# A five-row ring, thirty rows to a loop pass and evenly dealt gathers in the expert stage of a streaming encoder

## The chip, the cores and the metric

The kernel runs on 1 core of one Trainium2 chip. The metric is device time of one execution in microseconds (us). It has five instruction streams: TensorE (PE, with its weight loads as PEld), VectorE (DVE), ScalarE (ACT), GpSimd (POOL) and SyncE (SP, which here issues loads). They order themselves by semaphores: an instruction adds to one, another stream waits until it holds a number.

## What is computed

One layer of a streaming encoder: an input projection, an RWKV-7 head group and a FoX attention group, an output projection and a LayerNorm, then a mixer over 16384 single-neuron experts ("PEER") and a last LayerNorm. The change touches the mixer alone. In the reference it is:

```python
def block(xt):                               # 256 prompt tokens, or 64 tokens of the running stream
    ...                                      # idx: per token and head the 16 chosen experts, gate: their weights
    act = jax.nn.gelu(jnp.einsum('thkd,td->thk', peer_u[idx], xt).astype(f32), approximate=False)
    return jnp.einsum('thk,thkd->td', (gate * act).astype(peer_v.dtype), peer_v[idx])
```

`peer_u` and `peer_v` have 16384 rows of 1024 numbers.

## The kernel before, in words

Tokens and experts. There are 320 tokens: 256 of the prompt (`TM`) and 64 of the running stream (`DEC`). The experts stand as 128 rows (`NI`) of 128. For the prompt tokens the kernel does not gather: it computes with all experts and a matrix of weights W that is zero where an expert was not chosen. For the 64 running tokens the second half (the product with `peer_v`) is done by gathering the chosen rows.

Two stages follow each other on PE. In **up**, each of the 128 rows of `peer_u` (four 128x256 quarters, loaded by SP into the four buffers `hraw`, two quarters in each) is split by ACT and POOL into a high and a low part (`hhiq`, `hlo`) and multiplied with the tokens in three matmuls for each of eight blocks. ACT makes the GELU; the values of the running tokens go through `gd` to a DRAM tensor `gsc`. In rows 44 to 107 of up PE also multiplies one-hot matrices (`oh`), from which DVE makes W; `s_grid` counts these, 64 in all.

In **down** (the function `down` on PE, ACT and DVE), each of the 128 rows of `peer_v` is one load `vraw` of 128x1024 numbers, 512 KB. For row e: ACT writes the high part of W's row (`Wh`, `down_w`), DVE the low part (`Wl`); ACT writes the high part of v (`vhi`, `down_v`), DVE the low part (`vlo`) over the raw row itself. PE then runs 8 blocks of three 128x128 by 128x256 matmuls (`three`: hi by Wh, hi by Wl, lo by Wh), 24 in all, and adds 1 to `s_down`. Every stream goes through its own instructions in order: ACT does, for row e, a wait for `s_down` of e-1, then `Wh` of row e, then a wait for the load, then `vhi` of row e+1. DVE does `Wl` of row e, then `vlo` of row e+1.

The ring. Row e lies in slot e % 4 (`RING` is 4, `VRAW_AT` the addresses). SP reloads a slot when PE has done with it: the load of row e waits for `s_down` of e-3, so until row e-4 is done (lines 573 to 577). Rows 0 and 1 are loaded one after the other in the late part of up, behind the wait for `s_grid`; rows 2 and 3 in halves as the last `hraw` buffers, whose place they take, come free.

The gathers. For each of the 64 (head, choice) numbers n (`HD` is 64) POOL issues one indirect DMA of single numbers (`act_of`, tile `acts`, from `gsc`) and two that gather 128 rows of 512 numbers each into `vr` (`row_of`, line 708): one gathered row of 512 KB. There are four buffers `vr`; gather n waits until DVE is through with gather n-4 (by `s_ys`). DVE adds each gathered row, times `coef`, into `Ys` (`gathered`, line 2175). `coef` is made eight numbers at a time from `acts`. POOL first issues 8 `acts`, then for each n the two gathers and one `acts` eight ahead, and adds `H1s` once in eight. At the end PE multiplies `Ys` into the result in its last row.

The loops. On PE, ACT and DVE down is written out for rows 0 to 15 (`DFROM`), then runs a loop of 8 passes (`NB`) of 12 rows (`DPER`) and 8 gathered rows (`DGATH`): DVE takes a gathered row in two rows of three, from row 17 to row 111. Rows 112 to 127 are written out and have none.

Of the kernel before, what the change touches and what calls it, by code (L numbers as in the profile page):

```python
# [33 lines left out]
H, HD = 8, 64  # L34
# [52 lines left out]
N_ITEMS = I_WQ + 2 * PH  # L87
# [99 lines left out]
def build(nc, xT, cols, wbig, wf, w2a2, g2, keysT, ckT, cv, clf, s0T, uT, vE,  # L187
          yT, wkvo, ko, vpo, vso, lfo, sho):
    ctx = ExitStack()
    with ctx:  # L190
# [21 lines left out]
        def sem(name):  # L212
            return ctx.enter_context(nc.semaphore(name))
# [16 lines left out]
        hole_at = BASE + NK * TQ * 4  # L230
# [34 lines left out]
        vr = [mid.put(f"vr{i}", [P, D]) for i in range(4)]  # L265
# [4 lines left out]
        VRAW_AT = (hole_at + 4096, vraw1_at, ring_at, ring_at + 4096)  # L270
# [79 lines left out]
        for x, t in zip("bkv", (bN, kN, vN)):  # L350
# [93 lines left out]
        s_vraw = [sem(f"s_vraw{i}") for i in range(4)]  # L444
# [6 lines left out]
        s_vr, s_acts = [sem(f"s_vr{i}") for i in range(4)], sem("s_acts")  # L451
# [21 lines left out]
        def head(h):  # L473
            return h // 2, HD * (h % 2)

        def v_landed(e, k=0):

            return k * (16 * DPER // RING) + 16 * (e // RING + (1 if e % RING < 2 else 2))

        CHUNKS = (slice(0, CH), slice(CH, P))  # L480
        block = ctx.enter_context(nc.Block())
# [3 lines left out]
        def _(sp):  # L485
# [72 lines left out]
            with sp.Fori(1, last) as k:  # L558
                for q in range(4):
                    sp.wait_ge(s_up_mm, k * 8 + (2 * q - 6))  # L560
                    sp.dma_start(hraw[q][:], uT[bass.ds(k * 4 + q, 1)].rearrange("a p c -> (a p) c")).then_inc(s_hraw[q], 16)
            sp.wait_ge(s_grid, NGR)
            for q in range(2):
                sp.dma_start(vraw[q][:].rearrange("p (b c) -> p b c", b=2), vE[2 * q:2 * q + 2].rearrange("b p c -> p b c")).then_inc(s_vraw[q], 16)
            for k in range(last, 2 * NI // 4):
                for q in range(4):
                    sp.wait_ge(s_up_mm, k * 8 + 2 * q - 6)
                    sp.dma_start(hraw[q][:], uT[k * 4 + q]).then_inc(s_hraw[q], 16)
            for q in range(4):
                sp.wait_ge(s_up_mm, 4 * NI - 6 + 2 * q)  # L570
                half = slice(512 * (q % 2), 512 * (q % 2) + 512)
                sp.dma_start(vraw[2 + q // 2][:, half], vE[4 + q]).then_inc(s_vraw[2 + q // 2], 16)
            with sp.Fori(1, NI // RING) as k:
                for q in range(RING):
                    sp.wait_ge(s_down, k * RING + (q - 3))
                    sp.dma_start(vraw[q][:].rearrange("p (b c) -> p b c", b=2),
                                 vE[bass.ds(k * (2 * RING) + 2 * q, 2)].rearrange("b p c -> p b c")).then_inc(s_vraw[q], 16)
# [10 lines left out]
        def _(pool):  # L588
# [111 lines left out]
            def act_of(n):  # L700
                nc.gpsimd.indirect_dma_start(acts[:, n:n + 1], None, gsc.rearrange("e i (t o) -> (e i t) o", o=1),
                                             bass.IndirectOffsetOnAxis(aix[:, n:n + 1], 0)).then_inc(s_acts, 16)

            def row_of(n):
                if n >= 4:
                    pool.wait_ge(s_ys, n - 1)
                for x in range(2):
                    nc.gpsimd.indirect_dma_start(vr[n % 4][:, 512 * x:512 * x + 512], None, vE.rearrange("a p c -> (a p) c"),  # L708
                                                 bass.IndirectOffsetOnAxis(vix[x][:, n:n + 1], 0)).then_inc(s_vr[n % 4], 16)

            pool.wait_ge(s_ys, 1)
            own(nc.gpsimd.memset(fold[:], 0.0))
# [5 lines left out]
            for n in range(DGATH):  # L718
                act_of(n)
            pool.wait_ge(s_down, 1)  # L720
            nc.gpsimd.memset(ones2[:], 1.0 / D).then_inc(s_onesg, 1)
            for n in range(HD):
                row_of(n)
                if n % DGATH == DGATH - 5:
                    k = n // DGATH
                    nc.gpsimd.tensor_tensor(H1s[:, k, :], H1h[:, k, :].bitcast(F32), H1l[:, k, :].bitcast(F32),
                                            ALU.add).then_inc(s_h1s, 1)
# [12 lines left out]
        def _(act):  # L740
# [7 lines left out]
            def A(out, in_, f, **kw):  # L748
                return nc.scalar.activation(out, in_, f, **kw)  # L749
# [308 lines left out]
                A(Wh[s][:], W[:, bass.ds(e, 1), :].rearrange("p a t -> p (a t)"), ACT.Copy).then_inc(s_wh, 1)  # L1058

            def down_v(x, k=0):  # L1060
                act.wait_ge(s_vraw[x % RING], v_landed(x, k))
                A(vhi[x % HIR][:], vraw[x % RING][:], ACT.Copy).then_inc(s_vhi, 1)

            def down(x, k=0):
                act.wait_ge(s_down, k * DPER + (x - 1))
# [39 lines left out]
        def _(pe):  # L1105
# [492 lines left out]
            def down(x, k=0, start=False, stop=False):  # L1598
                e = k * DPER + x
                pe.wait_ge(s_wl, e + 1)  # L1600
                pe.wait_ge(s_vlo, e + 1)
                hi_, lo_ = vhi[x % HIR], vlo[x % RING]
# [34 lines left out]
        def _(dve):  # L1637
# [8 lines left out]
            def tt(out, a, b, op):  # L1646
                return v.tensor_tensor(out, a, b, op)  # L1647
# [524 lines left out]
            def gathered(k, y):  # L2172
                dve.wait_ge(s_vr[y % 4], k * (8 * DGATH) + 32 * (y // 4 + 1))
                dve.wait_ge(s_ys, k * DGATH + (y + 2))
                v.scalar_tensor_tensor(Ys[:], vr[y % 4][:], coef[:, bass.ds(k * DGATH + y, 1)], Ys[:], ALU.mult,  # L2175
                                       ALU.add).then_inc(s_ys, 1)
# [11 lines left out]
            v.memset(Ys[:], 0.0).then_inc(s_ys, 1)  # L2188
            for e in range(2, DFROM):
                down(e)  # L2190
            with dve.Fori(0, NB) as k:
                for x in range(DPER):
                    down(DFROM + x, k)
                    if x == 0:
                        dve.wait_ge(s_acts, k * (16 * DGATH) + 16 * DGATH)
                        now = bass.ds(k * DGATH, DGATH)
                        tt(coef[:, now], acts[:, now], gat[:, now], ALU.mult).then_inc(s_coef, 1)
                        dve.wait_ge(s_coef, k + 1)
# [90 lines left out]
```

## Time and profile before

| | us |
|---|---|
| median of 3 runs | 1345.61 |
| lowest and highest | 1343.24, 1345.77 |
| the profiled execution, its own time | 1342.14 |
| its span, first to last instruction | 1340.2 |
| busy in the span: PE, PEld | 1287.6, 1218.7 |
| busy in the span: DVE, ACT, POOL | 974.1, 657.0, 730.7 |

The span is what the trace covers; 1.9 us of the execution lie around it. All times below are counted from the span's start. PE is busy in 96% of the span, but the end of a matmul is modelled and overlaps the next, so the distance from one matmul's start to the next one's says more than its duration. Down runs on PE from 936.5 us to 1322.6 us.

### The profile page before, as it was taken

The numbers are of one execution on the slowest core, as the hardware profiler recorded it, in microseconds if no ns is written. First come the engines' busy times: TensorE is split into PE (matmuls) and PEld (weight loads), VectorE is DVE, ScalarE is ACT, GpSimd is POOL, SyncE is SP. The second block draws the span as 40 slices with busy tenths as digits, with TensorE's granted clock in tenths as the row PEclk, the third lists the DMA queues.
The fourth block names the chain that finished last, engine by engine and source line by source line (L and its number), as shares of the span: only waits on it lengthen the run. The fifth ranks groups of instructions, "written<-read, shape, count | busy, mean of one in ns | idle before, by whom it ended". The sixth has DMA issues, their size and how long they took to land.

```text
span 1340.2 us, 32966 instructions
## 1 busy us (share of the span) xinstructions
PE 1287.6 (96%) x11242; PEld 1218.7 (91%) x11242; DVE 974.1 (73%) x2112; ACT 657.0 (49%) x1454; POOL 730.7 (55%) x869
## 2 busy tenths in 40 slices
PE   8999999989999999999999999999999999999996
PEld 5977787779898999999999999999999999999995
DVE  6337778765599999478888888612578877877856
ACT  4665544323434666654444444456454444444453
POOL 6000011321455999876666666687647787877400
PEclk8999999999999999999999999999999999999999
DMA  4352220004232555544444444555778988888752
GB/s 146 121 155 63 77 71 4 3 11 157 95 111 65 152 144 148 159 136 128 128 125 126 129 128 124 157 152 157 241 237 270 287 286 284 284 287 298 260 182 80
DMA packets 114004, 206.65 MB, mean 154 GB/s; under 512 B 30426, under 2 KB 31978, under 8 KB 113738
## 3 DMA queue, kind: packets, MB, share of 16 engines
q1 hardware_dynamic: 83210, 167.83, 40.2%
q0 software_dynamic: 12288, 33.60, 8.2%
q10 hardware_dynamic: 18432, 4.20, 1.5%
q8 instruction: 50, 0.82, 0.3%
q14 instruction: 24, 0.20, 0.1%
HBM read 198.38 MB, written 7.17 MB: 153 GB/s over the span
## 4 chain that ended last, share of the span: by engine, by line
PE 48%; POOL 22%; issue 13%; DVE 7%; DMA 6%; ACT 3%; POOLq 1%; DVEq 0%; SPq 0%; ACTq 0%
POOL hlo L672 22%; PE PS L1125 12%; PE PS L1127 11%; PE PS L1126 11%; DMA vraw<-in_vE 6%; PE PS L1221 1%; DVE Ys L2175 1%; PE PS L1405 1%; PE PS L1407 1%; PE PS L1390 1%; POOLq L670 1%; ACT vhi L749 1%; DVE Wl L1647 1%; PE PS L1132 1%; PE PS L1120 1%
## 5 line engine op out<-in xcount | busy, mean ns | idle before, releaser
L672 POOL TENSOR_TENSOR hlo<-hraw,hhiq 128x256 fp32r<-128x256 f32 x512 | 394.7, 781 | 139.0 <-ACT hhiq L749 134.3
L1125 PE MATMUL PS<-H1h,hhiq 128*128 128x320 f32 x1024 | 340.9, 333 | 6.4 <-POOL hlo L672 6.1
L749 ACT ACTIVATE hhiq<-hraw 128x256 fp32r<-128x256 f32 x508 | 211.2, 418 | 239.2 <-PE PS L1127 201.8
L1127 PE MATMUL PS<-H1h,hlo 128*128 128x320 f32 x1024 | 316.5, 309 | 0.0
L1126 PE MATMUL PS<-H1l,hhiq 128*128 128x320 f32 x1024 | 315.3, 308 | 0.0
L1125 PE MATMUL PS<-Wh,vhi 128*128 128x256 f32 x1024 | 293.1, 286 | 11.8 <-DVE Wl L1647 11.1
L1127 PE MATMUL PS<-Wh,vlo 128*128 128x256 f32 x1024 | 289.0, 282 | 0.0
L1126 PE MATMUL PS<-Wl,vhi 128*128 128x256 f32 x1024 | 288.8, 282 | 0.0
L1647 DVE TENSOR_TENSOR vlo<-vraw,vhi 128x1024 fp32r<-128x1024 f32 x128 | 157.5, 1231 | 90.7 <-ACT vhi L749 90.4
L1125 PEld LDWEIGHTS PS<-Wh,vhi 128*128 128x128 f32 x1024 | 194.8, 190 | 17.5 <-DVE Wl L1647 17.2
L1125 PEld LDWEIGHTS PS<-H1h,hhiq 128*128 128x128 f32 x1024 | 193.4, 189 | 12.1 <-POOL hlo L672 7.7
L749 ACT ACTIVATE vhi<-vraw 128x1024 fp32r<-128x1024 f32 x128 | 135.6, 1059 | 125.8 <-DMA vraw<-in_vE 125.4
L1127 PEld LDWEIGHTS PS<-Wh,vlo 128*128 128x128 f32 x1024 | 194.5, 190 | 0.0
L1126 PEld LDWEIGHTS PS<-Wl,vhi 128*128 128x128 f32 x1024 | 194.5, 190 | 0.0
L1126 PEld LDWEIGHTS PS<-H1l,hhiq 128*128 128x128 f32 x1024 | 193.6, 189 | 0.0
L1127 PEld LDWEIGHTS PS<-H1h,hlo 128*128 128x128 f32 x1024 | 192.3, 188 | 0.0
L708 POOL DMA_INDIRECT vr<-in_vE,vix x128 | 153.3, 1198 | 63.4 <-issue 36.1
L2106 DVE TENSOR_SCALAR oh<-iotak,pair 128x128 f32<-128x128 f32 x256 | 103.8, 405 | 45.8 <-PE PS L1562 39.1
L1647 DVE TENSOR_TENSOR W<-PS,W 128x256 f32 (+3 forms) x148 | 78.1, 529 | 64.5 <-ACT gd L749 60.6
L2107 DVE TENSOR_SCALAR oh<-iotak,pair,pairg 128x128 f32<-128x128 f32 x256 | 114.9, 449 | 0.0
L1562 PE MATMUL PS<-oh 128*128 128x128 f32 x512 | 98.0, 273 | 0.0
L650 POOL COPY shs<-pb 128x2 f32<-128x2 f32 x14 | 3.7, 266 | 156.2 <-ACT pb L749 156.2
(350 smaller groups left out, 2295.8 us busy)
## 6 DMA issues: line engine op xcount, KB each, us to landing
hraw<-in_uT SPq DMA_DIRECT2D x256, 256.0 KB, 2.6
vraw<-in_vE SPq DMA_DIRECT2D x126, 512.0 KB, 4.4
wraw<-in_wbig SPq DMA_DIRECT2D x50, 512.0 KB, 3.7
gsc<-gd ACTq DMA_DIRECT2D x128, 32.0 KB, 2.6
vr<-in_vE,vix POOLq DMA_INDIRECT x128, 4.9
xin<-in_xT SPq DMA_DIRECT2D x4, 336.0 KB, 4.0
out_yT<-XF SPq DMA_DIRECT2D x8, 160.0 KB
ckx<-in_ckT SPq DMA_DIRECT2D x2, 512.0 KB, 7.4
```

What stands on the lines that cost most here:

```text
L670: pool.wait_ge(s_hhi2, c + 1)
L672: nc.gpsimd.tensor_tensor(hlo[q // 2 % 4][:, cols_], hraw[q // 2 % 4][:, cols_], hhiq[q % 4][:].bitcast(F32), ALU.subtract).then_inc(s_hlo ...
L708: nc.gpsimd.indirect_dma_start(vr[n % 4][:, 512 * x:512 * x + 512], None, vE.rearrange("a p c -> (a p) c"), bass.IndirectOffsetOnAxis(vix[ ...
L749: return nc.scalar.activation(out, in_, f, **kw)
L1120: ins = mm(PS[:, VAR_BANK, 0:S.shape[2]], c1[:], S[:, k, :], start=(k == 0), stop=(k == PAIRS[n][-1]))
L1125: mm(out, whi_, xhi, start=start, stop=False)
L1126: mm(out, whi_, xlo, start=False, stop=False)
L1127: return mm(out, wlo_, xhi, start=False, stop=stop)
L1562: ins = mm(PS[:, 4 + slot % 4, P * x:P * x + P], oh[:, o_, 0, :], oh[:, o_, 1, :], start=True, stop=True)
L1647: return v.tensor_tensor(out, a, b, op)
L2106: v.tensor_scalar(oh[:, o_, 0, :], iotak[:], pair1[:, t], None, ALU.is_equal)
L2107: ins = v.tensor_scalar(oh[:, o_, 1, :], iotak[:], pair2[:, t], pairg[:, t], ALU.is_equal, ALU.mult)
```

## The change

Five things are changed, all around down. Semaphore counts and addresses follow.

1. The ring has five slots. From row 8 on the load of row e waits until row e-5 is done, and the row lies in slot (e-3) % 5. The fifth slot is the place of the fourth `vr` buffer.
2. In up, SP loads rows 0 to 4 and row 7 of v one at a time, one behind each group of four `hraw` loads. Rows 2, 3 and 4 (`EARLY`) go to the places of the three remaining `vr` buffers, which are not in use yet. Rows 5 and 6 take the places of the last `hraw` buffers, each as one load.
3. `vr` has three buffers; gather n waits until DVE is through with gather n-3, and the first three until PE is through with rows 2, 3 and 4.
4. DVE takes a gathered row in rows 9, 10, 12, 13, 15, 16, 18 and 19 (`G_FIRST`), then in every second row of a loop of thirty rows and three passes (rows 21 to 109), then in 11 rows from 110 to 125 (`G_LAST`).
5. `acts` come in batches of 8, 15, 15, 15 and 11. While POOL issues the gathers of one batch it issues the `acts` of the next, two behind a gathered row as long as more are to come than rows are left: two for each of the first seven rows, and one for the eighth, in the first batch.

```diff
-RING, HIR = 4, 3
-DFROM, DPER, DGATH = 16, 12, 8
-NB = HD // DGATH
+RING, HIR = 5, 3
+DFROM, DPER, DGATH = 20, 30, 15
+NB = 3
+DEND = DFROM + NB * DPER
+EARLY = range(2, 5)
+VRING = 3
+G_FIRST = (9, 10, 12, 13, 15, 16, 18, 19)
+G_LAST = (110, 111, 113, 114, 116, 117, 119, 120, 122, 123, 125)
+G0 = len(G_FIRST)
+BATCH = [0, *range(G0, G0 + NB * DGATH + 1, DGATH), HD]
...
             sp.wait_ge(s_grid, NGR)
-            for q in range(2):
-                sp.dma_start(vraw[q][:].rearrange("p (b c) -> p b c", b=2), vE[2 * q:2 * q + 2].rearrange("b p c -> p b c")).then_inc(s_vraw[q], 16)
             for k in range(last, 2 * NI // 4):
                 for q in range(4):
                     sp.wait_ge(s_up_mm, k * 8 + 2 * q - 6)
                     sp.dma_start(hraw[q][:], uT[k * 4 + q]).then_inc(s_hraw[q], 16)
-            for q in range(4):
-                sp.wait_ge(s_up_mm, 4 * NI - 6 + 2 * q)
-                half = slice(512 * (q % 2), 512 * (q % 2) + 512)
-                sp.dma_start(vraw[2 + q // 2][:, half], vE[4 + q]).then_inc(s_vraw[2 + q // 2], 16)
-            with sp.Fori(1, NI // RING) as k:
+                e = k - last
+                if e < EARLY[0]:
+                    v_row(e, s_vraw[e])
+                elif e in EARLY:
+                    v_row(e, s_early[e - EARLY[0]])
+                elif e == EARLY[-1] + 1:
+                    v_row(7, s_vraw[4])
+            for e in (5, 6):
+                sp.wait_ge(s_up_mm, 4 * NI - 4 * (6 - e))
+                v_row(e, s_vraw[v_home(e)])
+            for e in range(8, 13):
+                sp.wait_ge(s_down, e - 7 if e < 10 else e - 4)
+                v_row(e, s_vraw[v_home(e)])
+            with sp.Fori(2, NI // RING) as k:
                 for q in range(RING):
-                    sp.wait_ge(s_down, k * RING + (q - 3))
+                    sp.wait_ge(s_down, k * RING + (q - 1))
...
             def row_of(n):
-                if n >= 4:
-                    pool.wait_ge(s_ys, n - 1)
+                if n >= VRING:
+                    pool.wait_ge(s_ys, n)
+                else:
+                    pool.wait_ge(s_down, EARLY[0] + n + 1)
...
-            for n in range(HD):
-                row_of(n)
...
-                if n + DGATH < HD:
-                    if n % DGATH == 0:
-                        pool.wait_ge(s_acts, 16 * (n + DGATH))
-                    act_of(n + DGATH)
+            for b in range(len(BATCH) - 1):
+                coming = list(range(BATCH[b + 1], BATCH[b + 2])) if b + 2 < len(BATCH) else []
+                for n in range(BATCH[b], BATCH[b + 1]):
+                    row_of(n)
...
+                    if n == BATCH[b] and coming:
+                        pool.wait_ge(s_acts, 16 * BATCH[b + 1])
+                    for _ in range(2 if len(coming) > BATCH[b + 1] - n else 1):
+                        if coming:
+                            act_of(coming.pop(0))
...
             for e in range(2, DFROM):
                 down(e)
+                if e == G_FIRST[0]:
+                    weights(0, G0, 1)
+                if e in G_FIRST:
+                    gathered(G_FIRST.index(e))
             with dve.Fori(0, NB) as k:
                 for x in range(DPER):
                     down(DFROM + x, k)
                     if x == 0:
...
-                    if x % 3:
-                        gathered(k, x // 3 * 2 + x % 3 - 1)
-            for e in range(DFROM + NB * DPER, NI):
+                        weights(G0, DGATH, 2, k)
+                    if x % 2:
+                        gathered(G0 + x // 2, k)
+            for e in range(DEND, NI):
                 down(e)
+                if e == G_LAST[0]:
+                    weights(HD - len(G_LAST), len(G_LAST), NB + 2)
+                if e in G_LAST:
+                    gathered(HD - len(G_LAST) + G_LAST.index(e))
```

## Rows read from the trace of the kernel before

**Rows 1.** Waits in down: engine, line, waited for, total us, times, longest.

```profile
ACT vhi L749 <- DMA vraw<-in_vE: 125.4, 117, 2.8
PEld PS L1125 <- DVE Wl L1647: 17.2, 27, 2.0
```

**Rows 2.** Timeline of PE: first matmul of down's rows 0, 112 and 126.

```profile
936.51 0.28 PE L1125 MATMUL PS<-Wh,vhi 128*128 128x256 f32 x1
...
1275.67 0.28 PE L1125 MATMUL PS<-Wh,vhi 128*128 128x256 f32 x1
...
1315.50 0.29 PE L1125 MATMUL PS<-Wh,vhi 128*128 128x256 f32 x1
```

**Rows 3.** Timeline of PE: a wait at 1098 us and the matmuls after it.

```profile
1098.43 0.39 PE L1125 MATMUL PS<-Wh,vhi 128*128 128x256 f32 x1 [1.82 <-DVE Wl L1647]
...
1099.99 0.41 PE L1127 MATMUL PS<-Wh,vlo 128*128 128x256 f32 x1
...
1102.98 0.32 PE L1126 MATMUL PS<-Wl,vhi 128*128 128x256 f32 x1
```

**Rows 4.** DMA from 1000 to 1250 us: queues, and issues with median us to landing.

```profile
q1 hardware_dynamic: 22295, 42.98, 49.8%
q0 software_dynamic: 10213, 28.23, 36.8%
...
vraw<-in_vE SPq DMA_DIRECT2D x82, 512.0 KB, 4.5
```

**Rows 5.** All loads of v: landing, minimum, median, maximum.

```profile
DMA to landing us min/median/max: 3.5/4.4/5.5
```

**Rows 6.** Groups of DVE and ACT, 1000 to 1250 us: busy us, mean ns, idle before.

```profile
L1647 DVE TENSOR_TENSOR vlo<-vraw,vhi 128x1024 fp32r<-128x1024 f32 x82 | 101.0, 1232 | 49.2 <-ACT vhi L749 48.8
L2175 DVE SCALAR_TENSOR_TENSOR Ys<-vr,coef,Ys 128x1024 f32<-128x1024 f32 x54 | 69.7, 1290 | 0.0
L1647 DVE TENSOR_TENSOR Wl<-W,Wh 128x256 fp32r<-128x256 f32 x82 | 39.3, 479 | 2.6 <-ACT Wh L749 1.5 <-DVE coef L1647 0.5
...
L749 ACT ACTIVATE vhi<-vraw 128x1024 fp32r<-128x1024 f32 x81 | 85.9, 1060 | 93.5 <-DMA vraw<-in_vE 93.5
```

**Rows 7.** Timeline of PE, ACT and DVE at the start of PE's row 2.

```profile
942.39 0.28 PE L1125 MATMUL PS<-Wh,vhi 128*128 128x256 f32 x1
...
942.59 0.42 ACT L749 ACTIVATE Wh<-W 128x256 fp32r<-128x256 f32 x1 [1.41 <-PE PS L1127]
...
943.04 0.43 DVE L1647 TENSOR_TENSOR Wl<-W,Wh 128x256 fp32r<-128x256 f32 x1 [0.56 <-ACT Wh L749]
```

**Rows 8.** Timeline of POOL: first gather, the first H1s addition, eleven DMA issues between.

```profile
952.65 0.95 POOL L708 DMA_INDIRECT vr<-in_vE,vix  x1 [0.17 <-issue]
...
967.41 0.90 POOL L726 TENSOR_TENSOR H1s<-H1h,H1l 128x320 f32<-128x320 f32 x1
```

**Rows 9.** Groups of POOL, 1000 to 1250 us: busy us, mean ns, idle before.

```profile
L708 POOL DMA_INDIRECT vr<-in_vE,vix x108 | 131.8, 1220 | 38.3 <-issue 31.4 <-DVE Ys L2175 6.9
L701 POOL DMA_INDIRECT acts<-gsc,aix x50 | 58.6, 1171 | 15.8 <-issue 13.0 <-DMA acts<-gsc,aix 2.4
```

**Rows 10.** Gathers issued from 950 to 970 us: landing, minimum, median, maximum.

```profile
DMA to landing us min/median/max: 4.1/4.4/5.0
```

**Rows 11.** Ys over the whole span: ns minimum, median, maximum, first and last start.

```profile
L2175 DVE SCALAR_TENSOR_TENSOR Ys<-vr,coef,Ys x64: 1271/1279/1900, 986.3 to 1273.2; 128x1024 f32<-128x1024 f32 x64
```

**Rows 12.** Timeline of up around the two loads of v at 864 us.

```profile
868.25 0.72 ACT L749 ACTIVATE hhiq<-hraw 128x256 fp32r<-128x256 f32 x2 [2.55 <-DMA hraw<-in_uT]
...
869.52 0.42 PE L1125 MATMUL PS<-H1h,hhiq 128*128 128x320 f32 x1 [0.76 <-POOL hlo L672]
...
872.95 0.41 PE L1125 MATMUL PS<-H1h,hhiq 128*128 128x320 f32 x1 [1.41 <-POOL hlo L672]
```

**Rows 13.** SP's loads of hraw from 880 to 925 us: first and last start.

```profile
L568 SPq DMA_DIRECT2D hraw<-in_uT x26: 327/328/328, 880.3 to 924.3; - x26
```

**Rows 14.** Instruction packets from 1000 to 1265 us: count, MB, share.

```profile
q8 instruction: 2, 0.03, 0.0%
```

More of the change, by code:

```diff
@@ L264, in build @@
         Ys = mid.put("Ys", [P, D])
-        vr = [mid.put(f"vr{i}", [P, D]) for i in range(4)]
+        early_at = mid.pos
+        vr = [mid.put(f"vr{i}", [P, D]) for i in range(VRING)]
+        mid.put("early_room", [P, D])
         vhi1_at = mid.pos
@@ L269, in build @@
         mid.put("vraw1_room", [P, D])
-        VRAW_AT = (hole_at + 4096, vraw1_at, ring_at, ring_at + 4096)
+        VRAW_AT = (hole_at + 4096, vraw1_at, ring_at, ring_at + 4096, early_at + 4096 * VRING,
+                   *(early_at + 4096 * i for i in range(len(EARLY))))
         vraw = [at(f"vraw{i}", [P, D], x) for i, x in enumerate(VRAW_AT)]
@@ L443, in build @@
             sem(x) for x in ("s_unit", "s_blank", "s_oh", "s_grid", "s_w", "s_gm"))
-        s_vraw = [sem(f"s_vraw{i}") for i in range(4)]
+        s_vraw = [sem(f"s_vraw{i}") for i in range(RING)]
         s_vhi, s_vlo, s_wh, s_wl, s_down = (sem(x) for x in ("s_vhi", "s_vlo", "s_wh", "s_wl", "s_down"))
@@ L450, in build @@
         X_DONE, GELUS_OUT = 16, 16 + 16 * NI // 4
-        s_vr, s_acts = [sem(f"s_vr{i}") for i in range(4)], sem("s_acts")
+        s_vr, s_acts = [sem(f"s_vr{i}") for i in range(VRING)], sem("s_acts")
+        s_early = s_raw[0:len(EARLY)]
+        EARLY_IN = [16 * sum(raw_slot(i) == q for i in range(N_ITEMS)) + 16 for q in range(len(EARLY))]
         s_ys, s_coef = sem("s_ys"), sem("s_coef")
@@ L474, in head, with v_home @@
             return h // 2, HD * (h % 2)
+        def v_home(e):
+            return e if e < EARLY[0] else RING + e - EARLY[0] if e in EARLY else (e - len(EARLY)) % RING
         def v_landed(e, k=0):
-            return k * (16 * DPER // RING) + 16 * (e // RING + (1 if e % RING < 2 else 2))
+            return k * (16 * DPER // RING) + 16 * (1 if e < EARLY[0] else (e - len(EARLY)) // RING + 1)
         CHUNKS = (slice(0, CH), slice(CH, P))
@@ L561, in _, with v_row @@
                     sp.dma_start(hraw[q][:], uT[bass.ds(k * 4 + q, 1)].rearrange("a p c -> (a p) c")).then_inc(s_hraw[q], 16)
+            def v_row(e, signal):
+                sp.dma_start(vraw[v_home(e)][:].rearrange("p (b c) -> p b c", b=2),
+                             vE[2 * e:2 * e + 2].rearrange("b p c -> p b c")).then_inc(signal, 16)
             sp.wait_ge(s_grid, NGR)
-            for q in range(2):
-                sp.dma_start(vraw[q][:].rearrange("p (b c) -> p b c", b=2), vE[2 * q:2 * q + 2].rearrange("b p c -> p b c")).then_inc(s_vraw[q], 16)
             for k in range(last, 2 * NI // 4):
@@ L717, in _ @@
                 pool.wait_ge(s_row[x], GELUS_OUT)
-            for n in range(DGATH):
+            for n in range(BATCH[1]):
                 act_of(n)
@@ L721, in _ @@
             nc.gpsimd.memset(ones2[:], 1.0 / D).then_inc(s_onesg, 1)
-            for n in range(HD):
-                row_of(n)
[L724 to L727, printed above, removed]
-                if n + DGATH < HD:
-                    if n % DGATH == 0:
-                        pool.wait_ge(s_acts, 16 * (n + DGATH))
-                    act_of(n + DGATH)
+            for b in range(len(BATCH) - 1):
+                coming = list(range(BATCH[b + 1], BATCH[b + 2])) if b + 2 < len(BATCH) else []
+                for n in range(BATCH[b], BATCH[b + 1]):
+                    row_of(n)
+                    if n % KT == 3:
+                        k = n // KT
+                        nc.gpsimd.tensor_tensor(H1s[:, k, :], H1h[:, k, :].bitcast(F32), H1l[:, k, :].bitcast(F32),
+                                                ALU.add).then_inc(s_h1s, 1)
+                    if n == BATCH[b] and coming:
[3 more added lines that the diff above has]
+                            act_of(coming.pop(0))
             for k in range(1, 4):
@@ L1060, in down_v @@
             def down_v(x, k=0):
-                act.wait_ge(s_vraw[x % RING], v_landed(x, k))
-                A(vhi[x % HIR][:], vraw[x % RING][:], ACT.Copy).then_inc(s_vhi, 1)
+                if x in EARLY:
+                    act.wait_ge(s_early[x - EARLY[0]], EARLY_IN[x - EARLY[0]])
+                else:
+                    act.wait_ge(s_vraw[v_home(x)], v_landed(x, k))
+                A(vhi[x % HIR][:], vraw[v_home(x)][:], ACT.Copy).then_inc(s_vhi, 1)
             def down(x, k=0):
@@ L1601, in down @@
                 pe.wait_ge(s_vlo, e + 1)
-                hi_, lo_ = vhi[x % HIR], vlo[x % RING]
+                hi_, lo_ = vhi[x % HIR], vlo[v_home(x)]
                 for j in range(KT):
@@ L1618, in _ @@
                     down(DFROM + x, k)
-            for e in range(DFROM + NB * DPER, NI - 1):
+            for e in range(DEND, NI - 1):
                 down(e)
@@ L2164, in down_v @@
                 dve.wait_ge(s_vhi, k * DPER + (x + 1))
-                tt(vlo[x % RING][:], vraw[x % RING][:], vhi[x % HIR][:].bitcast(F32), ALU.subtract).then_inc(s_vlo, 1)
+                tt(vlo[v_home(x)][:], vraw[v_home(x)][:], vhi[x % HIR][:].bitcast(F32), ALU.subtract).then_inc(s_vlo, 1)
             def down(x, k=0):
@@ L2170, in down, with gathered, weights @@
                     down_v(x + 1, k)
[L2172 to L2175, printed above, removed]
+            def gathered(n, k=0):
+                dve.wait_ge(s_vr[n % VRING], k * (32 * DGATH // VRING) + 32 * (n // VRING + 1))
+                dve.wait_ge(s_ys, k * DGATH + (n + 2))
+                v.scalar_tensor_tensor(Ys[:], vr[n % VRING][:], coef[:, bass.ds(k * DGATH + n, 1)], Ys[:], ALU.mult,
                                        ALU.add).then_inc(s_ys, 1)
+            def weights(a, n, b, k=0):
+                dve.wait_ge(s_acts, k * (16 * DGATH) + 16 * (a + n))
+                now = bass.ds(k * DGATH + a, n)
+                tt(coef[:, now], acts[:, now], gat[:, now], ALU.mult).then_inc(s_coef, 1)
+                dve.wait_ge(s_coef, k + b)
             for r in range(NGR - 1, NI - E0):
@@ L2194, in _ @@
                     if x == 0:
[L2195 to L2198, printed above, removed]
-                    if x % 3:
-                        gathered(k, x // 3 * 2 + x % 3 - 1)
-            for e in range(DFROM + NB * DPER, NI):
+                        weights(G0, DGATH, 2, k)
+                    if x % 2:
+                        gathered(G0 + x // 2, k)
+            for e in range(DEND, NI):
                 down(e)
+                if e == G_LAST[0]:
+                    weights(HD - len(G_LAST), len(G_LAST), NB + 2)
+                if e in G_LAST:
+                    gathered(HD - len(G_LAST) + G_LAST.index(e))
             dve.wait_ge(s_h1s, KT)
```

7 lines of the change are left out of this document (4 added, 3 removed).

## Prediction

> **What bounds the kernel now.** I read the waits of down first, then PE's row starts, then the DMA queues, then the two streams that could run late in the new order, DVE and POOL.
>
> The waits [rows 1] show a chain: ACT sits idle for a load of v before 117 of its `vhi` (125.4 us in all, 2.8 at most), and PE waits 27 times for `Wl`, which DVE writes only after the `vlo` and `Ys` queued ahead of it. Most of ACT's waiting costs nothing; what counts is where PE's rows come late. Rows 112 to 126, where nothing is gathered, give PE's floor: (1315.50 - 1275.67) / 14 = 2.845 us a row [rows 2]. From row 0 to row 126 PE took 1315.50 - 936.51 = 378.99 us, the floor is 126 x 2.845 = 358.5, so 20.5 us are lost. About 1.5 of them are a change of clock: after an idle 1.82 us the matmuls from 1099.99 to 1102.98 start 0.21 apart and not 0.12 (14 x 0.09, and the edges), the granted clock being at its lower level of 1.2 GHz for that time [rows 3].
>
> The cause is the load. Between 1000 and 1250 us the loads of v hold the DMA engines 49.8% and the gathers 36.8% of the time [rows 4], that is 0.498 x 250 / 82 = 1.52 us for a row of v and 0.368 x 250 / 54 = 1.70 us for a gathered row (two issues). At the floor the present mix needs 1.52 + 2/3 x 1.70 = 2.65 of every 2.845 us, 93%. A load lands 3.5 to 5.5 us after its issue, 4.4 in the median [rows 5]. It is issued when PE begins row e-3, and ACT would take it 0.6 us after PE begins row e-2: 3.4 us, less than the fastest load.
>
> **The change part by part.** Ring of five: the issue moves one PE row earlier, to the beginning of row e-4, so ACT's time grows from 3.4 to 6.3 us, over the slowest landing of 5.5. Dealing evenly: one gathered row for two rows of v needs 1.52 + 0.85 = 2.37 us of 2.845, 83%. With both, ACT's wait should go. What is late next is DVE: `vlo` 1.23, `Wl` 0.48, `Ys` 1.29, and `vhi` on ACT 1.06 [rows 6]. On a row whose load is there, with PE beginning row e-1 at 0 (942.39 in the sample), `Wh` starts at 0.20, `Wl` at 0.65 [rows 7], `vhi` runs 0.6 to 1.7, `vlo` 1.7 to 2.95, `Ys` 2.95 to 4.25, and the next `Wl` ends at 4.7. PE wants it at 5.69. So a gathered row may come 1.0 us late before PE stands still, and in steady state nothing is lost. I take the 20.5 as recovered, apart from two places.
>
> First place: rows 110 to 125 have the old density of two gathered rows in three. The old order lost 20.5 us in 96 such rows, 0.21 each; 16 rows bound this at 3.4 us from above and, with the fifth slot, 0 from below. I take 1.0, nearer to 0 because the load's time is now over its slowest landing.
>
> Second place: the first batch. DVE wants gathered rows 0 to 7 in rows 9 to 19, one in 1.4 rows of v, and POOL has four issues for each (two gathers, two `acts`). Before, POOL had four rows gathered at 967 us and DVE took the first only at 986. POOL's first gather is at 952.65, and eleven issues later H1s starts, at 967.41: 14.76 / 11 = 1.34 us an issue [rows 8]. In the loaded stretch an issue costs (131.8 + 31.4 + 58.6 + 13.0) / 158 = 1.49 [rows 9]. New order: seven issues at 1.34 reach 962.0, when DVE begins its first `Ys`; 22 more and one H1s (1.06) stand before the last gather of row 7. I take 1.44 for these, between the ends but nearer to 1.49, since `Ys` now runs beside them: 962.0 + 22 x 1.44 + 1.06 = 994.8. It lands 4.4 us later (4.1 to 5.0 [rows 10]), at 999.2. `Ys` (0.1 + 1.28) and `Wl` of row 20 (0.1 + 0.48) follow, so PE begins row 20 at 1001.2. At the floor it would begin at 936.51 + 20 x 2.845 = 993.4. Loss: 7.8 us; with 1.34 and 4.1 it is 5.3, with 1.49 and 5.0 it is 9.5. Queued behind DVE's wait are `Wl` and `vlo` of the next row, and PE waits for both. The batch's fifteen new `acts` come at the same time, not later: the last is issued at about 996 and is wanted in row 20. After it POOL has three issues a row (4.5 us) for 5.69, so it catches up. The other gathers find a buffer: with three, gather n is issued when n-3 is added, four rows of v (11.4 us) ahead at the densest, for 7.5 us of issue and landing.
>
> A rule of the Trainium skill bears on this price. In [rows 11] `Ys` takes 1279 ns in the median and 1900 at most. The Trainium skill (SBUF — State Buffer, "SBUF: two separate sides") says that a VectorE operation with two SBUF inputs and a GpSimd operation that reads SBUF lock each other out of one port pair for a whole instruction. By that rule POOL's issues would stay long wherever `Ys` runs beside them, and the first batch would lose the 9.5; without it, the 5.3. The two group means (1.34 and 1.49) agree with it in direction.
>
> The stall has a second price. PE would stand still for about 3 us before row 17 and 2 to 3 before row 20; one idle 1.82 us was followed by the lower clock, 1.5 us lost [rows 3]. The gaps at 869 to 873 us were not. I take one such stretch, 1.5 (0 to 3).
>
> Up: the two loads issued together delayed `hraw`: ACT waited 2.55 us, and PE had gaps of 0.76 and 1.41 behind the modelled ends [rows 12]. A load of `hraw` is issued every (924.3 - 880.3) / 25 = 1.76 us [rows 13] for 12 matmuls, 0.147 each. So the gaps from start to start (1.07 and 1.72) lose 0.92 + 1.57, and the slow step after each 0.1: 2.7 us. Single loads, one behind four `hraw`, delay the next `hraw` by 0.76 + 1.52 - 1.76 = 0.5 us; a wait of about 1.5 is where PE's first gap would begin (2.55 less 1.0). So the 2.7 goes and nothing comes: six such places. If that cover fails, each costs up to 2.7.
>
> With one answer: the same 128 rows of v, 128 gathers, 64 `acts`, 8 H1s; `coef` in 5 pieces instead of 8 (0.16 each, under PE); 3 loop passes instead of 8, whose jumps show no idle PE now. The SP waits for `s_down` queue nothing behind them but later rows.
>
> Code length: between 1000 and 1265 us there are two instruction packets on that queue [rows 14] while the loop of 12 rows jumps seven times, so its body is kept. The Trainium skill (Runtime: NRT & Kernel Launch, "Instruction fetch mechanics") says that TensorE holds 2048 instructions and that a jump out of what is held stalls until the target is fetched. Thirty rows are 30 x 24 matmuls and as many weight loads, 1440, and would still be held; by a smaller store there would be two stalls.
>
> **Sum.** 20.5 + 2.7 - 1.0 - 7.8 - 1.5 = 12.9 us won. The profiled execution took 1342.1, so it would take 1329.2. It lies 3.5 below the median of the runs, 1345.6; on that the forecast is 1332.7, rounded to 1333.
>
> **Rivals.**
>
> (a) The first batch costs nothing: DMA issues are shorter, or DVE's lateness is absorbed. For it: POOL was four rows ahead at 967. Against: four issues of 1.34 are 5.4 us and DVE's pace is 4.1. Then 1345.6 - 20.5 - 2.7 + 1.0 = 1323.4.
>
> (b) The loads stay late: with five rows in flight the landing grows as much as the lead. It decides from a landing of about 7.3 us (6.3 and the 1.0 of slack). For it: at 87% the engines are nearly full. Against: demand falls to 83%. If half of the 20.5 stays, 1332.7 + 10.3 = 1343.
>
> (c) Loop code: two jumps at which PE's code is fetched anew, at some 2 us each (estimated from a landing's 3.5 us less what PE has queued): 1337.
>
> (d) Slower: POOL in the first batch. Each 0.1 us on an issue moves row 20 by 2.2 us. From a mean of 2.1 us an issue the 14.5 us more eat the gain, at 2.3 the kernel takes about 1350. For it: twice the `acts`, and `Ys` beside them. Against: no stretch had a mean over 1.5.
>
> (e) Up: each of the six loads makes PE stand still, for 1.0 us (the first gap alone) to 2.7: 1339 to 1349, 1344 in the middle. Against: the 0.5 us worked out above.
>
> **How the numbers follow.** Forecast 0.55 (1328 to 1338), (a) 0.18, (b) 0.11, (c) 0.06, (d) 0.04, (e) 0.06. The range goes from (a) with 1 us to spare, 1322, to just short of (b), 1342; below 1322 nothing is left to win, since 20.5 + 2.7 is all that is lost now. A measurement of this kernel tells 0.2%, 2.7 us, from no change: faster means under 1342.9. The forecast, (a) and (c) are faster, and half of (b): 0.85. Same: the rest of (b) and most of (e), 0.10. Slower: (d) and a little of (e), 0.05.
>
> **What would show it.** ACT's waits for v fall from 125 us to under 20, and landings stay at 4 to 5.5. PE's idle time stands in three or four gaps between rows 15 and 20, each ended by `Wl` behind a `Ys` that waited for a gather, some 8 us; rows 21 to 109 keep 2.845. The gaps at 869 and 873 are gone. The forecast is wrong if DVE waits under 2 us for gathers in the first batch (then a), if ACT still waits for v in rows 30 to 100 (b), if PE stops at rows 50 and 80 (c), or if up has new gaps after 870 (e).

## The result and the profile after

| | before | changed |
|---|---|---|
| median, us | 1344.42 (4 runs) | 1327.87 (4 runs, 1326.71 to 1331.08) |
| ratio, 95% interval | 1 | 0.9879 (0.9855 to 0.9904) |
| profiled execution, its span | 1342.14, 1340.2 | 1326.71, 1324.8 |

The change wins 16.5 us (12.9 to 19.5); the forecast was 12.9. The waits of the changed kernel from 860 to 1320 us (engine, line, waited for; us in all, times, longest) show where it came from:

```profile
DVE Ys L2211 <- DMA vr<-in_vE,vix: 12.1, 8, 5.7
...
PEld PS L1161 <- DVE Wl L1683: 7.7, 4, 4.8
...
ACT vhi L782 <- DMA vraw<-in_vE: 1.9, 3, 0.9
```

ACT's waits for v fell from 125.4 us and 117 times [rows 1] to 1.9 and 3. A new wait stands in their place, DVE for gathered rows, 8 times. PE's timeline, at the first matmuls of down's rows 0, 13, 14, 17, 20, 22, 110 and 126:

```profile
932.67 0.28 PE L1161 MATMUL PS<-Wh,vhi 128*128 128x256 f32 x1
...
970.47 0.39 PE L1161 MATMUL PS<-Wh,vhi 128*128 128x256 f32 x1 [0.44 <-DVE Wl L1683]
...
975.41 0.38 PE L1161 MATMUL PS<-Wh,vhi 128*128 128x256 f32 x1 [1.80 <-DVE Wl L1683]
...
988.82 0.39 PE L1161 MATMUL PS<-Wh,vhi 128*128 128x256 f32 x1 [4.62 <-DVE Wl L1683]
...
998.85 0.28 PE L1161 MATMUL PS<-Wh,vhi 128*128 128x256 f32 x1
...
1004.55 0.28 PE L1161 MATMUL PS<-Wh,vhi 128*128 128x256 f32 x1
...
1254.62 0.28 PE L1161 MATMUL PS<-Wh,vhi 128*128 128x256 f32 x1
...
1300.07 0.28 PE L1161 MATMUL PS<-Wh,vhi 128*128 128x256 f32 x1
```

Rows 22 to 126 take (1300.07 - 1004.55) / 104 = 2.842 us each: nothing is lost there, rows 110 to 126 included ((1300.07 - 1254.62) / 16 = 2.841). Rows 0 to 20 take 66.2 us where the floor of [rows 2] gives 56.9: 9.3 lost, in three gaps. The largest, before row 17, read on DVE and POOL (start, duration, in brackets the idle time before and what ended it), with POOL's first gather for comparison:

```profile
949.52 1.23 POOL L738 DMA_INDIRECT vr<-in_vE,vix  x1 [0.16 <-issue]
...
979.08 1.69 POOL L738 DMA_INDIRECT vr<-in_vE,vix  x1 [0.30 <-issue]
981.08 1.17 POOL L738 DMA_INDIRECT vr<-in_vE,vix  x1 [0.31 <-issue]
982.55 0.94 POOL L729 DMA_INDIRECT acts<-gsc,aix  x1 [0.30 <-issue]
...
992.49 0.95 POOL L738 DMA_INDIRECT vr<-in_vE,vix  x1 [0.30 <-issue]
```

```profile
973.74 1.28 DVE L2211 SCALAR_TENSOR_TENSOR Ys<-vr,coef,Ys 128x1024 f32<-128x1024 f32 x1 [2.19 <-DMA vr<-in_vE,vix]
...
978.67 1.29 DVE L2211 SCALAR_TENSOR_TENSOR Ys<-vr,coef,Ys 128x1024 f32<-128x1024 f32 x1 [0.70 <-DMA vr<-in_vE,vix]
...
980.20 1.22 DVE L1683 TENSOR_TENSOR vlo<-vraw,vhi 128x1024 fp32r<-128x1024 f32 x1
987.14 1.28 DVE L2211 SCALAR_TENSOR_TENSOR Ys<-vr,coef,Ys 128x1024 f32<-128x1024 f32 x1 [5.72 <-DMA vr<-in_vE,vix]
...
996.77 1.29 DVE L2211 SCALAR_TENSOR_TENSOR Ys<-vr,coef,Ys 128x1024 f32<-128x1024 f32 x1 [0.66 <-DMA vr<-in_vE,vix]
```

POOL waits for no other engine from 938 us to its last gather of the batch at 992.49, and the second half of the sixth gathered row goes out at 981.08. It is there at 987.1; DVE has stood still for 5.72 us, and `Wl` of row 17 with it. After that gap the clock granted is the lower level of 1.2 GHz for a while (from 988.8 to 992.5 us 0.54 of full speed in the mean): matmuls start 0.21 apart. After the gap of 1.80 before row 14 it stayed at full speed.

```profile
989.38 0.42 PE L1161 MATMUL PS<-Wh,vhi 128*128 128x256 f32 x1
...
992.38 0.36 PE L1163 MATMUL PS<-Wh,vlo 128*128 128x256 f32 x1
```

In up, ACT still waits 2.41 us for `hraw` at one place, and one of the two gaps of [rows 12] is left. Both come before the first single load of v, which SP issues at 869.8 us:

```profile
866.07 0.72 ACT L782 ACTIVATE hhiq<-hraw 128x256 fp32r<-128x256 f32 x2 [2.41 <-DMA hraw<-in_uT]
...
867.34 0.42 PE L1161 MATMUL PS<-H1h,hhiq 128*128 128x320 f32 x1 [0.62 <-POOL hlo L700]
```

The DMA engines from 1000 to 1250 us (queue: packets, MB, share; issues with median us to landing), to set beside [rows 4], and the landing of all loads of v beside [rows 5]:

```profile
q1 hardware_dynamic: 23929, 46.13, 56.9%
q0 software_dynamic: 8610, 23.92, 28.7%
...
vraw<-in_vE SPq DMA_DIRECT2D x88, 512.0 KB, 4.4
```

```profile
DMA to landing us min/median/max: 3.4/4.4/6.8
```

The loads land no sooner than before, the slowest even later (6.8 us and not 5.5). They are asked for sooner.

### The profile page after: what moved, and what is told of

The parts are those of the page before. It is cut to its first block, busy times and chain, and to the rows that moved or that the text cites. A ratio compares the mean times of both kernels' runs of the same rounds, so it can differ in the third digit from the quotient of the medians.

```text
span 1324.8 us, 32820 instructions
## 1 busy us (share of the span) xinstructions
PE 1280.8 (97%) x11242; PEld 1216.1 (92%) x11242; DVE 1014.3 (77%) x2109; ACT 647.2 (49%) x1454; POOL 716.5 (54%) x869
## 4 chain that ended last, share of the span: by engine, by line
PE 56%; POOL 24%; issue 12%; DVE 5%; ACT 2%; DMA 1%; POOLq 1%; SPq 0%; DVEq 0%; ACTq 0%
POOL hlo L700 21%; PE PS L1161 15%; PE PS L1163 14%; PE PS L1162 14%; POOL acts L729 2%; PE PS L1257 1%; POOL vr L738 1%; PE PS L1441 1%; PE PS L1443 1%; PE PS L1426 1%; POOLq L698 1%; PE PS L1156 1%; PE PS L1168 1%; DVE wlo L1683 1%; DVE XF L1683 0%
## 5 line engine op out<-in xcount | busy, mean ns | idle before, releaser
L738 POOL DMA_INDIRECT vr<-in_vE,vix x128 | 145.2, 1134 | 110.2 <-DVE Ys L2211 83.8
L782 ACT ACTIVATE Wh<-W 128x256 fp32r (+1 forms) x128 | 53.5, 418 | 191.4 <-PE PS L1163 191.4
L2143 DVE TENSOR_SCALAR oh<-iotak,pair,pairg 128x128 f32<-128x128 f32 x256 | 139.1, 543 | 0.0
L2142 DVE TENSOR_SCALAR oh<-iotak,pair 128x128 f32<-128x128 f32 x256 | 119.0, 465 | 10.3 <-ACT gd L782 6.4
```

What stands on the lines that cost most here:

```text
L738: nc.gpsimd.indirect_dma_start(vr[n % VRING][:, 512 * x:512 * x + 512], None, vE.rearrange("a p c -> (a p) c"), bass.IndirectOffsetOnAxis( ...
L2142: v.tensor_scalar(oh[:, o_, 0, :], iotak[:], pair1[:, t], None, ALU.is_equal)
L2143: ins = v.tensor_scalar(oh[:, o_, 1, :], iotak[:], pair2[:, t], pairg[:, t], ALU.is_equal, ALU.mult)
```

## Where the 15.4 us between the two profiled executions lie

Down's rows 0 to 126: 378.99 before, 367.40 after, 11.6 won. In up the second gap is gone: 1.8 (1.57 and the slow step, and a little of the first). The other 2.0 lie in up before the first load of v, where both kernels run the same code: a loop pass of four rows takes 17.59 us in one and 17.49 in the other (the chain of work, start, duration; first the kernel before, then the changed one):

```profile
842.03 0.85 issue
...
859.62 0.86 issue
```

```profile
840.12 0.85 issue
...
857.61 0.85 issue
```

The experiments below have either pace, and row 0 of down begins between 932.0 and 936.8 us in the kernels that have the changed kernel's up. So up to 4 or 5 us between any two profiles need not be the change's.

## Experiments

Each is timed beside the kernel before on the same chip; the ratios are to that. The changed kernel stands at 0.9879.

**1. The lead taken back.** Loads are issued one PE row later from row 10 on, all else as in the changed kernel. (Rows 8 and 9 are outside the rule that the section on the change gives for rows from 8 on: in both kernels they wait only until rows 0 and 1 are done, the `e - 7` here.)

```diff
-                sp.wait_ge(s_down, e - 7 if e < 10 else e - 4)
+                sp.wait_ge(s_down, e - 7 if e < 10 else e - 3)
...
-                    sp.wait_ge(s_down, k * RING + (q - 1))
+                    sp.wait_ge(s_down, k * RING + q)
```

> The changed kernel with one thing undone: from row 10 on the load of a row of v is issued one PE row later, at the beginning of row e-3 as in the kernel before (five slots, the even dealing and the early loads stay). Theory 1 (the lead): ACT again has 3.4 us for a load that takes 3.4 to 6.8, so it waits at nearly every row (over 80 waits, over 60 us), and PE loses part of what it lost before, 5 to 15 us: 1333 to 1343. Rival (the dealing alone): at 83% load of the DMA engines the loads come in time anyway; ACT may wait, PE loses under 1 us: 1328, as the changed kernel.

Measured: 1345.6 us, ratio 1.0011 (0.9993 to 1.0028). The whole gain is gone. Its waits from 900 to 1300 us, and PE's rows 22, 110 and 126:

```profile
ACT vhi L782 <- DMA vraw<-in_vE: 111.7, 96, 2.7
...
DVE Ys L2211 <- DMA vr<-in_vE,vix: 8.5, 3, 5.4
```

```profile
1005.98 0.39 PE L1161 MATMUL PS<-Wh,vhi 128*128 128x256 f32 x1 [0.35 <-DVE Wl L1683]
...
1270.82 0.28 PE L1161 MATMUL PS<-Wh,vhi 128*128 128x256 f32 x1
...
1319.98 0.28 PE L1161 MATMUL PS<-Wh,vhi 128*128 128x256 f32 x1
```

Rows 22 to 126 lose 314.0 - 104 x 2.842 = 18.4 us, 14.8 of them up to row 110. The loads land as they did (4.3 in the median), 96 of them too late for ACT. One PE row of lead is worth 18 us. The even dealing without it wins little (18.4 us lost here, 20.5 in the kernel before), and the first batch's stall takes that.

**2. The old density, with the long lead.** DVE takes 21 gathered rows in 30 (the old dealing had 20), one before row 20.

```diff
-DFROM, DPER, DGATH = 20, 30, 15
+DFROM, DPER, DGATH = 20, 30, 21
-G_FIRST = (9, 10, 12, 13, 15, 16, 18, 19)
-G_LAST = (110, 111, 113, 114, 116, 117, 119, 120, 122, 123, 125)
+G_FIRST = (19,)
+G_LOOP = tuple(x for x in range(DPER) if x % 3 or x == 15)
+G_LAST = ()
-                    for _ in range(2 if len(coming) > BATCH[b + 1] - n else 1):
+                    for _ in range(-(-len(coming) // (BATCH[b + 1] - n))):
```

> The changed kernel with the other thing undone: the ring and the early loads stay, but DVE takes 21 gathered rows in 30 (one in row 19, then 21 in each pass, none after row 109), a little over the old density of two in three; the DMA engines then have 1.52 + 0.7 x 1.70 = 2.71 us of work for each 2.845. Theory 1 (the lead): rows 21 to 109 stay within 0.03 us of 2.84 and lose at most 3 us; as only one gathered row is wanted before row 20, the 9.3 us lost there go too: 1319 to 1322. Rival (the dealing): ACT's waits for v come back, rows 21 to 109 lose 15 to 20 us as before: 1334 to 1339.

Measured: 1339.75 us, ratio 0.9969 (0.9955 to 0.9983). Both theories failed: the time is the rival's, the wait is not.

```profile
DVE Ys L2212 <- DMA vr<-in_vE,vix: 21.7, 13, 3.8
...
ACT vhi L783 <- DMA vraw<-in_vE: 0.4, 1, 0.4
```

ACT waits for v 0.4 us in all. DVE waits for gathers 21.7. PE's large gaps lie between 1042 and 1149 us, in the two passes in which POOL issues `acts` too, and none after 1185, in the third pass, which has as many gathers but no `acts` to fetch. PE's rows 80 and 110:

```profile
1184.20 0.39 PE L1162 MATMUL PS<-Wh,vhi 128*128 128x256 f32 x1 [0.15 <-DVE Wl L1684]
...
1269.47 0.28 PE L1162 MATMUL PS<-Wh,vhi 128*128 128x256 f32 x1
```

These 30 rows take 85.27 us, 2.842 each: nothing is lost, though from 1190 to 1265 us the DMA engines are busy 91% of the time (54.8% and 36.4%) and the loads take 5.5 us to land in the median. So full DMA engines are not what costs. POOL's groups, 990 to 1130 us and then 1150 to 1265 us (busy, mean ns, idle before):

```profile
L739 POOL DMA_INDIRECT vr<-in_vE,vix x59 | 71.4, 1211 | 24.4 <-issue 17.4 <-DVE Ys L2212 7.1
L730 POOL DMA_INDIRECT acts<-gsc,aix x29 | 36.1, 1244 | 8.8 <-issue 7.9 <-DMA acts<-gsc,aix 0.9
...
L739 POOL DMA_INDIRECT vr<-in_vE,vix x56 | 58.7, 1049 | 39.3 <-DVE Ys L2212 27.5 <-issue 11.7
```

In the first stretch POOL is hardly ever without work: (71.4 + 17.4 + 36.1 + 7.9) / 88 = 1.51 us an issue. Three make 4.5 us, and a gathered row is wanted every 30 / 21 x 2.842 = 4.06. A third theory: what the dense dealing costs is POOL's time, not the DMA engines'.

**3. The dense dealing with half the gather issues.** The two halves of a row of `peer_v` are laid side by side, so one indirect DMA gathers 4 KB a partition.

```diff
-                for x in range(2):
-                    nc.gpsimd.indirect_dma_start(vr[n % VRING][:, 512 * x:512 * x + 512], None, vE.rearrange("a p c -> (a p) c"),
-                                                 bass.IndirectOffsetOnAxis(vix[x][:, n:n + 1], 0)).then_inc(s_vr[n % VRING], 16)
+                nc.gpsimd.indirect_dma_start(vr[n % VRING][:], None, vE.rearrange("a p c -> (a p) c"),
+                                             bass.IndirectOffsetOnAxis(vix[0][:, n:n + 1], 0)).then_inc(s_vr[n % VRING], 16)
...
-        "vE": a["peer_v"][0].reshape(NK, NK, 2, 512).transpose(1, 2, 0, 3).reshape(2 * NK, P, 512),
+        "vE": a["peer_v"][0].reshape(NK, NK, D).transpose(1, 0, 2),
```

> The dense dealing of the second experiment (21 gathered rows in 30, one before row 20) together with the single gather of the third: the DMA engines have the same 95% of work, POOL has two issues for a gathered row and not three. In the second experiment ACT no longer waited for v (0.4 us) but DVE waited for gathers (21.7 us). Theory 3 (what the dense dealing costs beside the long lead is POOL's time: three issues of 1.49 us are 4.5 for a pace of 4.06): with two issues, 3 us, nothing is lost in rows 20 to 110: 1317 to 1321. Rival (the DMA engines are full at 95%, gathers and loads land late): rows 20 to 110 still lose over 10 us: 1329 or more.

Measured: 1321.16 us, ratio 0.9821 (0.9796 to 0.9845). Its waits, and PE's rows 22 and 110:

```profile
ACT vhi L782 <- DMA vraw<-in_vE: 5.4, 6, 1.5
...
DVE Ys L2209 <- DMA vr<-in_vE,vix: 0.5, 1, 0.5
```

```profile
999.39 0.28 PE L1161 MATMUL PS<-Wh,vhi 128*128 128x256 f32 x1
...
1249.70 0.28 PE L1161 MATMUL PS<-Wh,vhi 128*128 128x256 f32 x1
```

88 rows in 250.3 us, 2.844 each: with the same bytes as in experiment 2, nothing is lost. The third theory stands. The edit alone would not rule out the rival (full DMA engines), because the new order of `peer_v` also halves the packets of the loads of v (12663 on their queue from 1000 to 1250 us, where the changed kernel has 23929, for 46.1 MB in both); the third pass of experiment 2 does that.

**4. The first batch: single gathers in the changed kernel.** The edit of experiment 3 alone.

> The changed kernel with the two halves of a row of peer_v laid side by side, so that one indirect DMA gathers 128 rows of 1024 numbers where two gathered 512 each: the same bytes, half of POOL's gather issues, 31 issues and not 39 before row 20. Theory 2 (POOL's issues are the price of the first batch): 8 issues of 1.4 us fewer bring the last gather of the batch 11 us forward; the 9.3 us lost before row 20 shrink to 0 to 2: 1319 to 1321. Rival (the landing of the gathered bytes on the loaded DMA engines is the price): the same bytes come as late, 8 to 9 us stay lost: 1327 to 1328.

Measured: 1318.77 us, ratio 0.9822 (0.9799 to 0.9844). PE's rows 0, 20 and 126:

```profile
932.04 0.28 PE L1160 MATMUL PS<-Wh,vhi 128*128 128x256 f32 x1
...
989.04 0.31 PE L1160 MATMUL PS<-Wh,vhi 128*128 128x256 f32 x1
...
1290.18 0.28 PE L1160 MATMUL PS<-Wh,vhi 128*128 128x256 f32 x1
```

Row 20 begins 57.0 us after row 0 and not 66.2: the 9.3 are gone, with the same bytes gathered. The rival falls: the gathers land later than in the changed kernel (5.2 us in the median, there 4.7), and the loss is gone all the same. This kernel beats the kernel before and the changed one; its interval does not touch the changed kernel's.

**5. The first batch: five gathered rows and not eight.** The edit to the number of `acts` is that of experiment 2.

```diff
-G_FIRST = (9, 10, 12, 13, 15, 16, 18, 19)
-G_LAST = (110, 111, 113, 114, 116, 117, 119, 120, 122, 123, 125)
+G_FIRST = (9, 11, 14, 17, 19)
+G_LAST = tuple(e for e in range(110, 127) if e not in (113, 117, 121))
```

> The changed kernel with five gathered rows and not eight before row 20 (rows 9, 11, 14, 17, 19) and fourteen and not eleven after row 109; 30 POOL issues and not 39 before row 20, as two halves each. Theory 2 (POOL's issues): five rows can be had by row 19, the 9.3 us shrink to 0 to 2; the last rows, 14 gathered in 17, cost 0 to 3: 1319 to 1323. Rival (landing): each of the five gathers comes 1 to 2 us late as the third and fourth did, 4 to 6 us stay lost: 1324 or more.

Measured: 1319.94 us, ratio 0.9825 (0.9802 to 0.9848). No wait of DVE for a gather is left, and the fourteen in the last seventeen rows cost nothing: row 126 begins 358.1 us after row 0, as in experiment 4 (1290.18 - 932.04 = 358.1).

**6. The same issues in another order.** One `act` behind each gathered row of the first batch, the last eight behind the eighth.

```diff
-                    for _ in range(2 if len(coming) > BATCH[b + 1] - n else 1):
+                    for _ in range(len(coming) if n + 1 == BATCH[b + 1] else 1):
```

> The changed kernel with the same POOL issues before row 20 in another order: one act behind each gathered row, and the last eight of the fifteen behind the eighth row (39 issues as before). Theory 2a (it is the sum of POOL's issues up to row 20): the gathers come in time, PE's gaps at rows 13 to 19 shrink to under 2 us, but the last act lands as late as before and the wait for them moves to row 20 or 21: 5 to 9 us lost there, total within 3 us of the changed kernel. Rival (it is the two acts between the gathers alone): the 9.3 us fall below 3: 1319 to 1322.

Measured: 1328.08 us, ratio 0.9872 (0.9845 to 0.9900), the changed kernel's time. Rows 20, 21 and 22:

```profile
994.23 0.39 PE L1161 MATMUL PS<-Wh,vhi 128*128 128x256 f32 x1
...
1002.30 0.58 PE L1161 MATMUL PS<-Wh,vhi 128*128 128x256 f32 x1 [4.94 <-DVE Wl L1683]
...
1007.34 0.28 PE L1161 MATMUL PS<-Wh,vhi 128*128 128x256 f32 x1
```

The gaps before row 20 are gone and one of 4.94 stands behind it, with the slower row after it: 13.1 us for two rows of 5.7. The price of the first batch is the sum of POOL's issues up to row 20, whatever their order.

**7. The two loads in up together again.**

```diff
             sp.wait_ge(s_grid, NGR)
+            for e in range(2):
+                v_row(e, s_vraw[e])
...
-                if e < EARLY[0]:
-                    v_row(e, s_vraw[e])
-                elif e in EARLY:
+                if e in EARLY:
```

> The changed kernel with rows 0 and 1 of v loaded together again, right behind the wait for s_grid, as before; all else stays. My price: the two loads delay hraw, and PE's second gap of 1.41 us behind the modelled end comes back beside the one of 0.6 that stayed: 1.5 to 2 us slower in up, 1329 to 1330. Rival (the gaps at 869 and 873 belong to the change of pace at the end of the one-hot rows, whatever is loaded): up as in the changed kernel, one gap of about 0.6.

Measured: 1329.86 us, ratio 0.9896 (0.9868 to 0.9924). The times can't be told from the changed kernel's, the traces can:

```profile
867.27 0.42 PE L1161 MATMUL PS<-H1h,hhiq 128*128 128x320 f32 x1 [0.33 <-POOL hlo L700]
...
870.76 0.40 PE L1161 MATMUL PS<-H1h,hhiq 128*128 128x320 f32 x1 [1.45 <-POOL hlo L700]
```

The second gap is back (1.45, before 1.41). A gap of 1.4 to 1.9 us stands in the three profiles with the pair of loads (before, here and experiment 8, where it is the only one) and in none of the seven without. The first is not the pair's: in the changed kernel it comes with no load of v issued yet. Nor is it in every version: experiments 1, 5 and 8 have no such gap, the others one of 0.3 to 0.8 somewhere from 866 to 909 us. What makes it is open.

**8. Single gathers in the kernel before.** The edit of experiment 3, in the old ring and dealing.

> The kernel before with the single gather: ring of four, old dealing, two POOL issues for a gathered row and not three. Theory 1 (the loads of v are late by their lead): it loses what it lost, within 3 us of the kernel before. Rival (POOL, at 94% in that stretch, set the old pace: 3 x 1.49 = 4.47 us for 1.5 rows of 2.98): the rows go to 2.85 to 2.9, 8 us or more faster.

Measured: 1352.77 us, ratio 1.0064 (1.0041 to 1.0086): slower, which neither side expected. Relieving POOL does not help where the lead is short, so POOL alone did not set the old pace. That it costs another 9 us shows in the waits and in the loads' landing:

```profile
ACT vhi L748 <- DMA vraw<-in_vE: 105.9, 81, 4.6
```

```profile
DMA to landing us min/median/max: 2.6/4.3/7.8
```

Fewer waits than before, but up to 4.6 us and not 2.8, and loads that take up to 7.8 and not 5.5. (With the long lead they took up to 6.8 with half rows, in the changed kernel, and up to 7.6 with whole ones, in experiment 3.) That whole gathered rows put more bytes at once ahead of a load of v is an explanation that I only argue; no run separates it.

## Why the prediction was right, and where it was not

- **The lead.** Right, and shown by experiment 1: the 20.5 us of rows 0 to 126 came from loads asked for one PE row too late, and rows 22 to 126 now keep the floor. That landings stay at 4 to 5.5 us was wrong: the slowest took 6.8, more than the new lead of 6.3. ACT waited three times, 0.9 at most, under the 1.0 by which a row may be late. The 1.0 put down for rows 110 to 125 was 0.
- **The dealing.** The step that says the even dealing is needed to bring the DMA engines from 93% to 83% was wrong. Their measured share hardly fell, from 86.6% [rows 4] to 85.6%, and with the long lead they carry the load of the dense dealing (2.842 us a row in the third pass of experiment 2, 2.844 in experiment 3). It is needed for POOL: three issues of about 1.5 us don't fit into the 4.06 us of experiment 2. The old density of two in three wants one in 4.27, less than three issues of 1.49, so by this estimate the long lead alone would have met POOL there as well; that exact density was not run. The number came out right because the change has both.
- **The first batch.** Right in cause, which experiments 4, 5 and 6 show; in size partly by luck. 7.8 and 1.5 for the clock were forecast, 9.3 measured, but the clock's 1.5 is no part of it. Row 20 began 2.1 us after the last `Ys` of the batch did (996.77 to 998.85), as worked out, that `Ys` waited for its gather, and POOL waited for nobody: the fifteen slow matmuls of row 17 lay under that wait. What took the 1.5 more was POOL's chain, set against PE's row 0: its first gather began 16.85 us after that and not 16.14, and the 29 issues and one `H1s` up to the last gather took 42.97 us and not 42.15; landing and the rest took about what was put down. POOL's mean issue from 962.45 to 992.49 us was 1.44 (20 issues and one `H1s` of 1.2), the value taken. The place was half wrong: the gaps were to stand before rows 17 and 20, and stood before rows 13, 14 and 17, because `Ys` could take the third, fourth and sixth gathered row only 5.6 to 6.1 us after their last issue began and not 4.4, and the eighth was then late by 0.66 only.
- **The port rule.** By the Trainium skill (SBUF — State Buffer, "SBUF: two separate sides") a VectorE operation with two SBUF inputs and a GpSimd operation that reads SBUF lock each other out. The trace agrees; what was wrong is that the prediction had this begin with `Ys`. `vlo` and `Wl` have two SBUF inputs as well, and they run all through down. Of the changed kernel's 192 issues, 26 began while DVE stood still and 66 in the last 0.12 us of one of its operations; all took 0.94 to 0.95 us. 82 began inside such an operation, over 0.12 us before its end, and took 1.21 in the mean, up to 1.97; 81 of them ended 0.77 to 0.87 us after that operation did. (The other 18 began together with one, within 0.03 us: eight took 0.94 or 0.95, ten longer.) In the lines above, `Ys` ends at 979.96 and the issue of 979.08 at 980.77, `vlo` ends at 981.42 and the issue of 981.08 at 982.25; the one of 982.55, with DVE idle, takes 0.94. The 1.34 of the prediction, taken as the price without the lock, held some of it already (`vlo` and `Wl` ran then, `Ys` did not). The 29 issues up to the last gather of the first batch took 33.2 us where 29 of 0.945 take 27.4, so by estimate some 5.8 of the 9.3 us are this waiting. So is what made POOL too slow in experiment 2: three issues of 0.945, with the 0.30 between two, are 3.7 us and would fit into 4.06. No run takes the overlap away, so both are estimates.
- **Up.** The term of 2.7 was mis-sized: 1.8 went. The first gap was put down to the two loads; the changed kernel has it before any load of v. The single loads cost PE nothing there, as worked out; two of the other six profiles with them have one gap of 0.5 or 0.7 in that stretch.
- **Loop code.** Six packets come on the instruction queue from 1000 to 1250 us and not two [rows 14], and PE has no gap at rows 50 and 80. Two stalls, as a smaller store would have given, were not there.
- **The total.** The forecast of 1333 lies 5 us above the measured median. Of this 1.4 are down (10.2 expected, 11.6 won), and up gave 0.9 less than expected; the rest is scatter of the kind shown above, in the medians and in the profiled executions.

## What to carry to other kernels

Before adding a buffer, set the time from a load's issue to its use beside the slowest landing: here 3.4 us against 5.5, and one more PE row of lead (6.3) was worth 18 us, while less load on the same DMA engines was worth little without it. When loads become early, look for the engine that was hidden behind them: count its instructions up to the first deadline, because their sum decides and not their order, and see what lengthens them: here an issue took 0.94 us beside an idle VectorE and up to 1.97 inside one of its two-input operations. An edit that is right in the new state (the single gather) may lose in the old one, so try it there where it will be used.

## What I had not expected of the hardware

DMA issues of GpSimd follow VectorE closely: 81 of 82 that began inside a two-input operation of VectorE ended 0.8 us after it, within 0.05. In experiment 8, with gathers of 4 KB a partition in one DMA (landing 5.8 us in the median, 9.1 at most), loads of v beside them landed up to 7.8 us after issue, where the kernel before with two DMAs of 2 KB had 5.5, though the bytes are the same; that the one makes the other is not shown. With the long lead, loads of up to 7.6 us (experiment 3) cost next to nothing. And a loop of up with the same code runs at 17.49 us a pass in one execution and 17.59 in another, each steadily through the stage; what decides it is open.
